# A streaming encoder layer: weights in DRAM by partition, and a few orders changed at the seams

## The chip, the cores and the metric

One core of one Trainium2 chip runs the kernel. The time is device microseconds of one execution; before the change it is 4539.43 us, the median of 3 runs (4534.58 to 4544.7). The profile is of one further execution, of 4533.94 us, whose span is 4532.2 us.

## The reference

One inference step of a one-layer encoder for 640 tokens (512 of a prompt, 8 x 16 of running streams), model width 2048, all in float32:

```
p  = x @ w_in                              # q, k, v of two mixers and two gates
yA = chunk-band attention; yB = windowed grouped attention
h  = LayerNorm1(alpha*x + (sigmoid(gA)*(yA@w_proj_a) + sigmoid(gB)*(yB@w_proj_b)) @ w_out)
y  = LayerNorm2(alpha*h + PEER(h))
```

PEER scores 128 x 128 product keys, takes 16 of the 16384 experts for each token and each of 8 heads, and sums gate * gelu(u_e . h) * v_e over them. `peer_u` and `peer_v` have 16384 rows of 2048 float32 (8 KB a row).

## The kernel before

**Weights as a stream.** The host puts all weights into one DRAM array `wstream` of 606 units of 128 x 2048 float32 (1 MB each). SyncE's queue (`block.sync`, L342 to L363) loads one unit after the other into two buffers `raw[0]` and `raw[1]`. Every unit is split for a product of full precision: `w_hi` is the unit rounded to float32r, and `w_lo` the rest, raw - w_hi. TensorE multiplies w_hi by mv_hi, w_hi by mv_lo and w_lo by mv_hi, and adds. The first 134 units (U_LATE) come as whole units, and GpSimd does both halves of the split (`split`, L375: one rounding, four subtractions). The last 472 transfers are half units of 128 x 1024 (236 units): ScalarE rounds each half (`split_high`, L1064), and GpSimd subtracts (`low`, L368).

**Stages in order.** Projection (34 units), gates beside the two attentions (32), the two output projections (16), `w_out` (16), layer norm, the PEER query (16), and then the experts. 384 of the 640 tokens go through all 16384 experts densely: 128 u units, which give activations, and 128 v units, which give outputs. The other 256 tokens are gathered, one row of 8 KB for each of 128 tokens at a time (1 MB), by indirect DMAs that GpSimd issues (`gather`, L395, numbered n); VectorE multiplies each with the tokens (`gather_step`, L1440). 512 gathers are needed, with four row buffers; gather n goes out once step n - 4 is done.

**The gate stage.** Before the experts, 384 x 16384 gate weights are built: in 96 steps (q = 0 to 95) TensorE multiplies one-hot matrices (L718) and beside them works off u units 8 to 19 of the experts; ScalarE copies each step's result out of PSUM (L1046), prepares the one-hots of step q + 2 (`gate_rows`, L1028), takes Gelu of a finished early unit (`early_activation`, L1002), and after every 8 steps stores 2 MB of gates to DRAM (L1055, rows of 512 B). Of the last two early units, one ends at q = 87 and one at q = 95, and each time a store follows.

**The seam.** After step 95 ScalarE waits for the last stores (L1061, L1062), then rounds units 134 and 135 in four halves, then issues the load of the first gates (`load_gates`, 768 KB) and of four early activations (`load_acts`), and goes on to the groups (`act_unit`). GpSimd's order there is: the subtractions of unit 134, gather 13, the subtractions of unit 135, gather 14, a wait for the stores, gather 15, and then for every unit (`position`) a subtraction, a gather, a subtraction, a gather. TensorE waits for the first half of w_lo of unit 134. Each later unit k needs ScalarE's rounding, which comes behind what ScalarE does before it in program order:

```
for w in range(2):
    act.wait_ge(g_stored[w], 16 + 16 * (GBLK // 2))
    act.wait_ge(act_stored[w], 16 * (N_EARLY // 2))
...
for s in range(2):
    act.wait_ge(unit_done, U_LATE - 1 + s)
    for h in range(2):
        split_high(s, 0, h)
```

**Start.** SyncE issues units 0 and 1. ScalarE issues four of eight loads of the input `x_t` (640 KB each, `load_moving`, L802), and then for each of 16 slices waits for its load, issues another (for the first four loads), and rounds the slice to mv_hi (L794); VectorE makes mv_lo (L1189). TensorE takes the slices in pairs.

**End.** After the last layer norm ScalarE adds the shift to each of 16 slices and issues its store (`store_y`, L1164), with a wait on its own semaphore between the two, and at the end waits for all stores.

Of the kernel before, what the change touches and what calls it, by code (L numbers as in the profile page):

```python
# [8 lines left out]
KT_N = D // P  # L9
# [115 lines left out]
def build(nc, x_t, wstream, u_rows, v_rows, cka, cva, ckb, cvb, rext, negs, bp_b, bs_b, sinks, lnp, lnrow, subk, consts, pt_out, y_out, n_out):  # L125
# [5 lines left out]
    with ExitStack() as ctx:  # L131
# [6 lines left out]
        def sem(name):  # L138
            return ctx.enter_context(nc.semaphore(name))
# [129 lines left out]

        mv_in = [sem(f"mv_in{q}") for q in range(KT_N // 2)]  # L270
        mvh_done, mv_ready = sem("mvh_done"), sem("mv_ready")
        const_in, tab_done = sem("const_in"), sem("tab_done")

        qkv_evac, gate_evac = sem("qkv_evac"), sem("gate_evac")
# [67 lines left out]
        @block.sync  # L342
        def _(sp):
            for s in range(2):
                sp.dma_start(raw[s][:, :], wstream[s]).then_inc(raw_full[s], 16)
            with sp.Fori(1, U_LATE // 2) as i:
                for s in range(2):
                    sp.wait_ge(split_done, 2 * i + s - 1)
                    sp.dma_start(raw[s][:, :], wstream[ds(2 * i + s, 1)].rearrange("a p c -> p (a c)")) \
                        .then_inc(raw_full[s], 16)  # L350
            for s in range(2):
                sp.wait_ge(split_done, U_LATE - 1 + s)
                for h, half in enumerate(HALVES):
                    sp.dma_start(raw[s][:, half], wstream[U_LATE + s][:, half]).then_inc(raw_half[s][h], 16)
            with sp.Fori(1, (UNITS - U_LATE) // 2) as i:
                for s in range(2):
                    for h, half in enumerate(HALVES):
                        if h == 0:
                            sp.wait_ge(low_first, 2 * i + s - 1)
                        else:  # L360
                            sp.wait_ge(split_done, U_LATE - 1 + 2 * i + s)
                        sp.dma_start(raw[s][:, half], wstream[ds(U_LATE + 2 * i + s, 1), :, half].rearrange("a p c -> p (a c)")) \
                            .then_inc(raw_half[s][h], 16)  # L363


        @block.gpsimd
# [419 lines left out]
        def _(act):  # L786
# [12 lines left out]
                    last = act.activation(cut(dst, h), acc(z, h), ACT.Copy)  # L799
                return last  # L800

            def load_moving(src, phase, after, after_last=()):  # L802

                for w in after:
                    act.wait_ge(*w)

                def load(q):
                    act.dma_start(Rt[:, 2 * q:2 * q + 2, :], src[2 * q:2 * q + 2].rearrange("k p t -> p k t")) \
                        .then_inc(mv_in[q], 16)

                for q in range(4):
                    load(q)
                for k in range(KT_N):
                    if k % 2 == 0:
                        act.wait_ge(mv_in[k // 2], 16 * phase + 16)
                        if k < 8:
                            if k == 6:
                                for w in after_last:
                                    act.wait_ge(*w)
                            load(k // 2 + 4)  # L820
                    copy_high(k)

            act.sem_inc(qkv_evac, 2)
            load_moving(x_t, 0, ())


            act.dma_start(cst[:, :], consts).then_inc(const_in, 16)
# [136 lines left out]
            def layer_norm(q, finish):  # L964
                for k in range(KT_N):
                    act.wait_ge(ln[q]["centered"], k + 1)
                    if k >= 2:
                        act.wait_ge(ln[q]["sq_used"], k - 1)
                    for (src, cols, out) in ln_parts[q]:
                        last = act.activation(sq_t[k % 2][:, cols], src(k), ACT.Square)  # L970
                    last.then_inc(ln[q]["squared"], 1)
                act.wait_ge(ln[q]["var"], 1)
                act.activation(rstd_t[:, 0:(T, N2)[q]], rstd_t[:, 0:(T, N2)[q]], ACT.Sqrt).then_inc(ln[q]["std"], 1)
                if q == 0:
                    act.sem_inc(q_evac, 2)
                for k in range(KT_N):
                    act.wait_ge(ln[q]["scaled"], k + 1)
                    finish(k, lnt[:, KT_N * (2 * q + 1) + k:KT_N * (2 * q + 1) + k + 1])
# [49 lines left out]
            def gate_rows(q):  # L1028
# [5 lines left out]
                                          scale=pick_t[0][:, tok:tok + 1])  # L1034
                last.then_inc(oh_gated, 1)

            act.sem_inc(g_evac, 2)
            early = TAIL
            for q in range(2):
                gate_rows(q)  # L1040
            for q in range(GATE_Q):
                blk, w, qq = q // 8, q // 8 % 2, q % 8
                act.wait_ge(g_full, q + 3)
                if qq == 0:
                    act.wait_ge(g_stored[w], 16 + 16 * (blk // 2))
                act.activation(g_buf[w][:, :, 4 * qq:4 * qq + 4],  # L1046
                               banks[:, 2 + q % 2, :].rearrange("p (t e) -> p e t", t=4), ACT.Copy).then_inc(g_evac, 1)
                if q + 2 < GATE_Q:
                    gate_rows(q + 2)
                if GATE_UNITS * (q + 1) >= KT_N * (early - TAIL + 1):  # L1050
                    early_activation(early, early % 2, early // 2)
                    early += 1
                if qq == 7:
                    act.wait_ge(g_evac, q + 3)
                    act.dma_start(G_s[:, :, blk, :, :].rearrange("g p e t -> p g (e t)"),  # L1055
                                  g_buf[w].rearrange("p (g e) t -> p g (e t)", e=EG)).then_inc(g_stored[w], 16)
# [3 lines left out]
            for w in range(2):  # L1060
                act.wait_ge(g_stored[w], 16 + 16 * (GBLK // 2))  # L1061
                act.wait_ge(act_stored[w], 16 * (N_EARLY // 2))  # L1062

            def split_high(s, pair, h):  # L1064

                act.wait_ge(raw_half[s][h], 16 * pair + 16)
                act.activation(w_hi[s][:, HALVES[h]], raw[s][:, HALVES[h]], ACT.Copy).then_inc(hi_late, 1)  # L1067

            def load_gates(g, q):
                act.wait_ge(w_prod, 1 + 4 * q)  # L1070
# [24 lines left out]
                act.wait_ge(unit_done, first + v + 1)  # L1095
                split_high(v % 2, (first - U_LATE) // 2 + 1 + v // 2, 1)

            for s in range(2):
                act.wait_ge(unit_done, U_LATE - 1 + s)
                for h in range(2):  # L1100
                    split_high(s, 0, h)
            def act_n_gelu_pass():
                act.activation(act_n, act_n, ACT.Gelu).then_inc(act_n_gelu, 1)

# [56 lines left out]
                    if v == 0 and g < GROUPS - 1:  # L1161
                        load_gates(g + 1, g + 1)

            def store_y(k, shift):  # L1164
                for (src, cols, out) in ln_parts[1]:
                    last = act.activation(src(k), src(k), ACT.Identity, bias=shift)
                last.then_inc(ln[1]["out"], 1)
                act.wait_ge(ln[1]["out"], k + 1)
                for (src, cols, out) in ln_parts[1]:
                    act.dma_start(y_out[k, :, cols], src(k)).then_inc(y_out_done, 16)  # L1170

            layer_norm(1, store_y)
            act.wait_ge(y_out_done, 16 * KT_N)


        @block.vector
        def _(dve):
            own = Own(dve, dve_own, dve_apart)

            dve.sem_inc(lsum_done, 1)  # L1180
# [124 lines left out]
            def layer_norm(q, between=None):  # L1305
                wide = [(cols, [out(z) for z in range(2)]) for (src, cols, out) in ln_parts[q]]
                dve.wait_ge(ln[q]["sum"], 1)
                for cols, out in wide:
                    last = dve.tensor_scalar(mean_t[:, cols], out[0], 1.0 / D, None, ALU.mult)
                own.done(last)  # L1310
                own.wait()
                parts = ln_parts[q] if q else [(lambda k: Rt[:, k, :], slice(0, T), None)]
                for k in range(KT_N):
                    for (src, cols, _) in parts:
                        last = dve.tensor_tensor(src(k), src(k), mean_t[:, cols], ALU.subtract)
                    last.then_inc(ln[q]["centered"], 1)
# [378 lines left out]
```

## Time and profile before

| what | value |
|---|---|
| median of 3 runs | 4539.43 us (4534.58 to 4544.7) |
| the profiled execution | 4533.94 us, span 4532.2 us |
| TensorE matmul busy | 4297.2 us (95%) |
| TensorE weight load busy | 4126.2 us (91%) |
| VectorE busy | 2617.9 us (58%) |
| GpSimd busy | 2637.1 us (58%) |
| ScalarE busy | 1160.6 us (26%) |
| granted TensorE clock, mean | 0.982 |
| DMA moved | 1083.77 MB, mean 239 GB/s |

Busy shares are means over stages with different limits. A matmul's end is modelled, so TensorE's 95% is not 95% of its peak. The chain of waits follows the last instruction back to what released it; the waits say who was idle and for whom; the DMA view gives for each queue its packets, its bytes and the time that its packets took as a share of 16 engines' time in the stretch asked for. q1 is SyncE's queue (the weights), q10 ScalarE's, q0 GpSimd's (the gathers).

### The profile page before, as it was taken

What the parts mean: (1) busy time and instruction counts of PE and PEld (TensorE: products, weight loads), DVE (VectorE), ACT (ScalarE), POOL (GpSimd) and SP (SyncE); (2) the same over time, 40 slices, a digit from 0 to 9 for tenths busy, and PEclk for the clock granted to TensorE, in tenths of its full rate; (3) what the DMA queues carried; (4) which work ended last, traced back from release to release, by engine and by line L of the source; (5) the groups of instructions that cost most, each with busy time, mean ns of one, the idle gap of its engine ahead of it and who ended that gap; (6) DMA issues with size and microseconds to landing.
All of it is one profiled execution on the core that took longest, in us unless ns stands there. A gap on an engine that the chain in (4) does not pass through costs nothing.

```text
span 4532.2 us, 70608 instructions
## 1 busy us (share of the span) xinstructions
PE 4297.2 (95%) x26508; PEld 4126.2 (91%) x26508; DVE 2617.9 (58%) x4232; ACT 1160.6 (26%) x2237; POOL 2637.1 (58%) x1665
## 2 busy tenths in 40 slices
PE   8999999999989999899998999999999999999997
PEld 8999888878879999799898999999999999999996
DVE  1000133344442312799996777777777777777776
ACT  1000122222231100311584222232332322322323
POOL 4444322222225455245766777787886877877873
PEclk9999999999999999999999999999999999999998
DMA  5222332322233322112588999999999999999994
GB/s 198 97 101 98 113 121 102 111 83 74 82 128 117 109 97 91 38 65 88 197 271 307 385 392 379 372 397 396 405 411 355 403 395 396 406 399 402 399 390 193
DMA packets 269132, 1083.77 MB, mean 239 GB/s; under 512 B 24560, under 2 KB 90224, under 8 KB 185328
## 3 DMA queue, kind: packets, MB, share of 16 engines
q0 software_dynamic: 74736, 544.24, 29.5%
q1 hardware_dynamic: 87264, 388.01, 23.1%
q10 hardware_dynamic: 107040, 150.53, 9.7%
q8 instruction: 28, 0.46, 0.0%
q14 instruction: 64, 0.52, 0.0%
HBM read 1020.44 MB, written 67.63 MB: 240 GB/s over the span
## 4 chain that ended last, share of the span: by engine, by line
PE 57%; DVE 15%; POOL 11%; DMA 8%; issue 7%; ACT 1%; ACTq 1%; DVEq 0%; POOLq 0%
PE banks L486 29%; PE banks L730 11%; PE banks L664 9%; POOL w_lo L372 7%; DMA work<-in_u_rows,idx_all 3%; POOL work L400 2%; DMA work<-in_v_rows,idx_all 2%; DVE mv_hi L1460 2%; DVE mv_lo L1459 2%; PE banks L555 2%; PE banks L517 2%; DMA work<-out_p 1%; DVE work L1446 1%; DMA rows_own<-in_u_rows,idx_all 1%; DVE banks L1449 1%
## 5 line engine op out<-in xcount | busy, mean ns | idle before, releaser
L372 POOL TENSOR_TENSOR w_lo<-w_raw,w_hi 128x1024 fp32r<-128x1024 f32 x472 | 1135.7, 2407 | 377.0 <-ACT w_hi L1067 366.9
L378 POOL TENSOR_SCALAR w_hi<-w_raw 128x2048 fp32r<-128x2048 f32 x134 | 281.5, 2101 | 1338.4 <-PE banks L486 1266.6
L486 PE MATMUL banks<-mv_hi,w_hi 128*128 128x256 f32 x3648 | 863.2, 318 | 65.2 <-DVE mv_lo L1189 37.3
L486 PE MATMUL banks<-mv_lo,w_hi 128*128 128x256 f32 x3648 | 835.9, 310 | 0.0
L486 PE MATMUL banks<-mv_hi,w_lo 128*128 128x256 f32 x3648 | 835.0, 310 | 0.0
L730 PE MATMUL banks<-mv_hi,w_hi 128*128 128x384 f32 x2048 | 698.7, 341 | 80.6 <-DVE work L1486 66.3
L486 PEld LDWEIGHTS banks<-mv_hi,w_hi 128*128 128x128 f32 x3648 | 652.1, 189 | 129.1 <-issue 102.3
L1067 ACT ACTIVATE w_hi<-w_raw 128x1024 fp32r<-128x1024 f32 x472 | 500.1, 1060 | 998.8 <-PE banks L730 650.8
L382 POOL TENSOR_TENSOR w_lo<-w_raw,w_hi 128x512 fp32r<-128x512 f32 x536 | 721.1, 1376 | 11.2
L664 PE MATMUL banks<-mv_hi,w_hi 128*128 128x384 f32 x2048 | 694.7, 339 | 15.8 <-POOL w_lo L372 14.1
L730 PE MATMUL banks<-mv_lo,w_hi 128*128 128x384 f32 x2048 | 693.5, 339 | 0.0
L730 PE MATMUL banks<-mv_hi,w_lo 128*128 128x384 f32 x2048 | 693.3, 339 | 0.0
L664 PE MATMUL banks<-mv_lo,w_hi 128*128 128x384 f32 x2048 | 686.2, 335 | 0.0
L664 PE MATMUL banks<-mv_hi,w_lo 128*128 128x384 f32 x2048 | 686.0, 335 | 0.0
L486 PEld LDWEIGHTS banks<-mv_lo,w_hi 128*128 128x128 f32 x3648 | 669.1, 189 | 0.0
L486 PEld LDWEIGHTS banks<-mv_hi,w_lo 128*128 128x128 f32 x3648 | 668.9, 189 | 0.0
L1446 DVE CUSTOM_DVE_ANT_0 work<-work,banks 128x2048 f32<-128x2048 f32 x191 | 435.9, 2284 | 132.6 <-DMA work<-in_u_rows,idx_all 124.9
L1449 DVE SCALAR_TENSOR_TENSOR banks<-work,subkt,banks 128x2048 f32<-128x2048 f32 x192 | 451.8, 2353 | 102.2 <-DMA work<-in_v_rows,idx_all 101.1
L730 PEld LDWEIGHTS banks<-mv_hi,w_hi 128*128 128x128 f32 x2048 | 391.5, 191 | 96.2 <-DVE work L1486 77.2
L664 PEld LDWEIGHTS banks<-mv_hi,w_hi 128*128 128x128 f32 x2048 | 386.3, 189 | 17.0 <-issue 15.7
L730 PEld LDWEIGHTS banks<-mv_hi,w_lo 128*128 128x128 f32 x2048 | 391.2, 191 | 0.0
L730 PEld LDWEIGHTS banks<-mv_lo,w_hi 128*128 128x128 f32 x2048 | 391.2, 191 | 0.0
(163 smaller groups left out, 4787.0 us busy)
## 6 DMA issues: line engine op xcount, KB each, us to landing
w_raw<-in_wstream SPq DMA_DIRECT2D x472, 512.0 KB
w_raw<-in_wstream SPq DMA_DIRECT2D x134, 1024.0 KB, 4.8
gate_matrix<-work ACTq DMA_DIRECT2D x12, 2048.0 KB
work<-gate_matrix ACTq DMA_DIRECT2D x32, 768.0 KB
out_p<-work ACTq DMA_DIRECT2D x34, 320.0 KB, 2.2
work<-out_p ACTq DMA_DIRECT2D x34, 320.0 KB, 3.3
gate_scratch<-work ACTq DMA_DIRECT2D x32, 320.0 KB, 2.2
work<-gate_scratch ACTq DMA_DIRECT2D x16, 640.0 KB, 3.9
```

The source lines that it names most:

```text
L372: pool.tensor_tensor(w_lo[s][:, part], raw[s][:, part], w_hi[s][:, part].bitcast(f32), ALU.subtract) \
L378: pool.tensor_scalar(w_hi[s][:, :], raw[s][:, :], 1.0, 0.0, ALU.mult, ALU.add).then_inc(hi_done, 1)
L382: last = pool.tensor_tensor(w_lo[s][:, part], raw[s][:, part], w_hi[s][:, part].bitcast(f32), ALU.subtract)
L400: pool.indirect_dma_start(rows_t[place(n)], None, (u_rows, v_rows)[pick // PICKS % 2], bass.IndirectOffsetOnAxis(ap=idx_all[:, pick:pick + ...
L486: last = pe.matmul(acc(dst, h), a[s][:, P * k:P * k + P], b[h][:, k, :], start=(k == k_first and n == 0), stop=(k == k_last and n == 2))
L517: last = pe.matmul(bank[:, 0:w], q_t[rows, end - P:end], k_t[rows, end - w:end], start=True, stop=True)
L555: last = pe.matmul(o, v_nat[:, P * kb + HD * hh:P * kb + HD * hh + HD], pt[:, P * c:P * c + P], start=(c == 0), stop=(c == nk - 1))
L664: last = pe.matmul(banks[:, bank, 0:N2], a[s][:, P * k:P * k + P], b[1][:, k, :], start=(k == 0 and n == 0), stop=(k == KT_N - 1 and n == 2))
L730: last = pe.matmul(banks[:, d, 0:N2], a[v % 2][:, at:at + P], b[z][:, e, :], start=(e == 0 and n == 0), stop=(e == EG - 1 and n == 2))
L1067: act.activation(w_hi[s][:, HALVES[h]], raw[s][:, HALVES[h]], ACT.Copy).then_inc(hi_late, 1)
L1446: ins = dve.tensor_tensor_reduce(rows, rows, nat, 1.0, 0.0, ALU.mult, ALU.add, act_n[:, pick % PICKS:pick % PICKS + 1])
L1449: ins = dve.scalar_tensor_tensor(nat, rows, act_n[:, pick % PICKS:pick % PICKS + 1], nat, ALU.mult, ALU.add)
```

## The change

The host transposes the stream (`ws.transpose(1, 0, 2)`), so that partition p's rows of all 606 units lie one after the other: the rows of one transfer, which were 8 KB apart, are now 606 x 8 KB = 4848 KB apart. Every load of the stream is written for that; sizes, counts and rows (8 KB, later 4 KB) stay.

The rounding of units 134 and 135 moves from behind the wait for the stores into the gate loop: unit 134 at q = 87 and unit 135 at q = 95, each behind the early activation and ahead of that step's gate store.

The 16 stores of `out_y` and the wait for them move from ScalarE to SyncE's queue.

SyncE loads unit 1 only when the second load of the input has landed. Ahead of its first slice ScalarE runs a copy of one column, which waits for a memset that VectorE does first.

```
--- before.py
+++ after.py
@@ block.sync
             for s in range(2):
-                sp.dma_start(raw[s][:, :], wstream[s]).then_inc(raw_full[s], 16)
+                if s:
+                    sp.wait_ge(mv_in[1], 16)
+                sp.dma_start(raw[s][:, :], wstream[:, s, :]).then_inc(raw_full[s], 16)
...
-                        sp.dma_start(raw[s][:, half], wstream[ds(U_LATE + 2 * i + s, 1), :, half].rearrange("a p c -> p (a c)")) \
+                        sp.dma_start(raw[s][:, half], wstream[:, ds(U_LATE + 2 * i + s, 1), half].rearrange("p a c -> p (a c)")) \
                             .then_inc(raw_half[s][h], 16)
+
+            for k in range(KT_N):
+                sp.wait_ge(ln[1]["out"], k + 1)
+                for (src, cols, out) in ln_parts[1]:
+                    sp.dma_start(y_out[k, :, cols], src(k)).then_inc(y_out_done, 16)
+            sp.wait_ge(y_out_done, 16 * KT_N)
@@ load_moving
                 for q in range(4):
                     load(q)
+                if first:
+                    act.wait_ge(blank_done, 1)
+                    act.activation(small[:, 15:16], small[:, 14:15], ACT.Copy)
@@ the gate loop of block.scalar
                 if GATE_UNITS * (q + 1) >= KT_N * (early - TAIL + 1):
                     early_activation(early, early % 2, early // 2)
                     early += 1
+                    if early >= N_EARLY - 1:
+                        for h in range(2):
+                            split_high((early - 1) % 2, 0, h)
                 if qq == 7:
                     act.wait_ge(g_evac, q + 3)
@@ behind the wait for the stores
-            for s in range(2):
-                act.wait_ge(unit_done, U_LATE - 1 + s)
-                for h in range(2):
-                    split_high(s, 0, h)
@@ the end of block.scalar
-                act.wait_ge(ln[1]["out"], k + 1)
-                for (src, cols, out) in ln_parts[1]:
-                    act.dma_start(y_out[k, :, cols], src(k)).then_inc(y_out_done, 16)
...
-            act.wait_ge(y_out_done, 16 * KT_N)
@@ block.vector
+            dve.memset(small[:, 14:15], 0.0).then_inc(blank_done, 1)
@@ kernel
-("wstream", ws)
+("wstream", ws.transpose(1, 0, 2))
```

## Rows read from the trace of the kernel before

**Rows 1.** Windows: stretch, length, busy PE, PEld, DVE, ACT, POOL, clock, DMA share, GB/s

```profile
2400.00:2500.00 100.00, 86.03 (x470) 85.40 (x471) 64.65 (x72) 34.32 (x39) 77.29 (x42) 0.90 0.93 345
...
3100.00:3300.00 200.00, 194.85 (x1110) 193.57 (x1109) 153.23 (x123) 58.18 (x69) 159.24 (x98) 0.99 1.00 402
```

**Rows 2.** Waits from 2420 to 4470 us: total us, times, longest us

```profile
DVE work L1446 <- DMA work<-in_u_rows,idx_all: 124.9, 94, 5.7
...
DVE banks L1449 <- DMA work<-in_v_rows,idx_all: 101.1, 99, 2.6
...
ACT w_hi L1067 <- DMA w_raw<-in_wstream: 3.5, 1, 3.5
```

**Rows 3.** DMA queues from 3100 to 3300 us: packets, MB, share of 16 engines

```profile
q0 software_dynamic: 7357, 53.56, 65.1%
q1 hardware_dynamic: 6698, 24.39, 32.0%
```

**Rows 4.** Chain of waits around the seam: start us, us, what

```profile
2385.50 0.06 issue
...
2397.79 8.92 DMA gate_matrix<-work
...
2420.89 2.39 POOL w_lo L372
...
2451.26 11.17 DMA work<-in_u_rows,idx_all
...
2468.41 8.63 PE banks L730 x48
```

**Rows 5.** Timeline of TensorE from 2409 us, the first instruction behind the seam

```profile
2410.49 0.69 PE L664 MATMUL banks<-mv_hi,w_hi 128*128 128x384 f32 x1 [14.11 <-POOL w_lo L372]
```

**Rows 6.** Timeline of ScalarE at step 88 and behind the store's wait

```profile
2383.70 0.60 ACT L1046 ACTIVATE work<-banks 128x512 f32<-128x512 f32 x1 [0.94 <-ACT work L1005]
...
2406.86 1.06 ACT L1067 ACTIVATE w_hi<-w_raw 128x1024 fp32r<-128x1024 f32 x1 [9.47 <-DMA gate_matrix<-work]
...
2408.83 0.45 ACTq L1081 DMA_DIRECT2D work<-early_act  x1
```

**Rows 7.** DMA queues: q10 from 2350 to 2353, both from 2356.6 to 2359.6 us

```profile
q10 hardware_dynamic: 1701, 0.87, 101.3%
...
q1 hardware_dynamic: 133, 0.51, 68.7%
q10 hardware_dynamic: 321, 0.16, 24.0%
```

**Rows 8.** The end, by line: ns min/median/max, first and last start us

```profile
L1329 DVE SCALAR_TENSOR_TENSOR work<-work,lnt x16: 614/615/619, 4513.1 to 4521.1; 128x384 f32<-128x384 f32 x16
...
L1166 ACT ACTIVATE work<-work,lnt x16: 614/614/617, 4513.8 to 4529.3; 128x384 f32<-128x384 f32 x16
...
L1170 ACTq DMA_DIRECT2D out_y<-work x16: 338/338/344, 4514.4 to 4529.9; - x16
```

**Rows 9.** Windows, the end while the stores run

```profile
4514.50:4530.00 15.50, 0.00 (x0) 0.00 (x0) 7.19 (x14) 9.22 (x15) 0.00 (x0) 0.50 0.51 184
```

**Rows 10.** Chain of waits at the start

```profile
1.30 8.61 DMA work<-in_x_t
...
10.34 1.28 ACT L794
...
12.57 9.53 DVE mv_lo L1189 x8
...
22.14 7.93 PE banks L486 x48
```

**Rows 11.** Windows at the start, GpSimd splitting in the first alone

```profile
12.57:20.87 8.30, 2.41 (x9) 2.44 (x10) 8.30 (x6) 6.39 (x19) 8.22 (x6) 1.00 1.03 403
20.87:31.75 10.88, 10.73 (x66) 10.33 (x65) 10.88 (x28) 4.60 (x12) 0.00 (x0) 1.00 0.94 336
```

**Rows 12.** Timeline of GpSimd: the split of unit 2, released by unit 0's end

```profile
35.65 1.92 POOL L378 TENSOR_SCALAR w_hi<-w_raw 128x2048 fp32r<-128x2048 f32 x1 [14.78 <-PE banks L486]
```

More of the change, by code:

```diff
@@ L271, in build @@
         mvh_done, mv_ready = sem("mvh_done"), sem("mv_ready")
+        blank_done = sem("blank_done")
         const_in, tab_done = sem("const_in"), sem("tab_done")
@@ L348, in _ @@
                     sp.wait_ge(split_done, 2 * i + s - 1)
-                    sp.dma_start(raw[s][:, :], wstream[ds(2 * i + s, 1)].rearrange("a p c -> p (a c)")) \
+                    sp.dma_start(raw[s][:, :], wstream[:, ds(2 * i + s, 1), :].rearrange("p a c -> p (a c)")) \
                         .then_inc(raw_full[s], 16)
@@ L353, in _ @@
                 for h, half in enumerate(HALVES):
-                    sp.dma_start(raw[s][:, half], wstream[U_LATE + s][:, half]).then_inc(raw_half[s][h], 16)
+                    sp.dma_start(raw[s][:, half], wstream[:, U_LATE + s, half]).then_inc(raw_half[s][h], 16)
             with sp.Fori(1, (UNITS - U_LATE) // 2) as i:
@@ L800, in evacuate, with load_moving @@
                 return last
-            def load_moving(src, phase, after, after_last=()):
+            def load_moving(src, phase, after, after_last=(), first=False):
                 for w in after:
@@ L823, in _ @@
             act.sem_inc(qkv_evac, 2)
-            load_moving(x_t, 0, ())
+            load_moving(x_t, 0, (), first=True)
             act.dma_start(cst[:, :], consts).then_inc(const_in, 16)
@@ L1035, in gate_rows, with split_high @@
                 last.then_inc(oh_gated, 1)
+            def split_high(s, pair, h):
+                act.wait_ge(raw_half[s][h], 16 * pair + 16)
+                act.activation(w_hi[s][:, HALVES[h]], raw[s][:, HALVES[h]], ACT.Copy).then_inc(hi_late, 1)
             act.sem_inc(g_evac, 2)
@@ L1062, in _ @@
                 act.wait_ge(act_stored[w], 16 * (N_EARLY // 2))
-            def split_high(s, pair, h):
-                act.wait_ge(raw_half[s][h], 16 * pair + 16)
-                act.activation(w_hi[s][:, HALVES[h]], raw[s][:, HALVES[h]], ACT.Copy).then_inc(hi_late, 1)
             def load_gates(g, q):
@@ L1162, in _, with shift_y @@
                         load_gates(g + 1, g + 1)
-            def store_y(k, shift):
+            def shift_y(k, shift):
                 for (src, cols, out) in ln_parts[1]:
@@ L1167, in store_y @@
                 last.then_inc(ln[1]["out"], 1)
-                act.wait_ge(ln[1]["out"], k + 1)
-                for (src, cols, out) in ln_parts[1]:
-                    act.dma_start(y_out[k, :, cols], src(k)).then_inc(y_out_done, 16)
-            layer_norm(1, store_y)
-            act.wait_ge(y_out_done, 16 * KT_N)
+            layer_norm(1, shift_y)
         @block.vector
         def _(dve):
+            dve.memset(small[:, 14:15], 0.0).then_inc(blank_done, 1)
             own = Own(dve, dve_own, dve_apart)
@@ L1671 @@
     arrays, args = {}, []
-    for name, arr in (("x_t", x_t), ("wstream", ws), ("u_rows", a["peer_u"]), ("v_rows", a["peer_v"]), ("cka", cka), ("cva", cva), ("ckb", ckb), ("cvb", cvb),
+    for name, arr in (("x_t", x_t), ("wstream", ws.transpose(1, 0, 2)), ("u_rows", a["peer_u"]), ("v_rows", a["peer_v"]), ("cka", cka), ("cva", cva), ("ckb", ckb), ("cvb", cvb),
                       ("rext", rext), ("negs", negs), ("bp_b", bp_b), ("bs_b", bs_b), ("sinks", sinks), ("lnp", lnp), ("lnrow", lnrow),
```

## The prediction

> **What bounds the kernel now.** I read the windows by stage first. In the expert stage, from about 2410 to 4470 us, TensorE is busy 194.85 of 200 us at a granted clock of 0.99, and the DMA engines are in use the whole time at 402 GB/s [rows 1]. Two limits lie close together there, so the waits have to say which ends last. VectorE stands 124.9 + 101.1 us for gathered rows, while ScalarE waited for a weight transfer only once, 3.5 us [rows 2]. So the weights are never late, but they share the engines with the gathers, which are: q1 takes 32.0% of the engines' time and q0 65.1% [rows 3]. Ahead of this stage the weights wait for TensorE (the split of unit 2 for 14.78 us [rows 12]); a longer transfer is hidden there.
>
> Next come the three seams in which TensorE stands. In the middle one, at 2400 us, TensorE does nothing for 14.11 us [rows 5], and the stretch around it has 86.03 of 100 us [rows 1]: the last gate store takes 8.92 us on the chain, GpSimd subtracts for the third late unit only at 2420.89, and the chain runs over GpSimd up to gather 22, which is issued at 2451.26, and reaches TensorE at 2468.41 [rows 4]. At the end, ScalarE works through 16 slices from 4513.8 to 4529.3, while VectorE had finished its own by 4521.7 [rows 8]. At the start, TensorE runs without a break only from 22.14 us [rows 10].
>
> The profiled execution (4533.94 us around a span of 4532.2) is 5.5 us under the median of the runs (4539.43). Savings are worked out in the trace and taken off the median. A difference under 0.2% (9 us) can't be told from none.
>
> **The end: 7.0 us less.** Before, a slice costs ScalarE (4529.3 - 4513.8) / 15 = 1.03 us: 0.614 for the addition, 0.338 for the store's issue, and the wait for its own result between them [rows 8]. The issue and the wait go to SyncE, whose weight loads are all done and whose 0.338 us a store fits into any spacing below. Then VectorE sets the pace: (4521.1 - 4513.1) / 15 = 0.533 us. An instruction of 0.614 us can follow at that spacing, since VectorE's own do. The last addition starts at 4513.8 + 15 x 0.533 = 4521.8 in place of 4529.3, 7.5 us earlier; if ScalarE kept 0.614 it would be 6.3. The stores then come close together: 184 GB/s at a share of 0.51 [rows 9] make 361 GB/s at full use, and 16 x 192 KB need 8.7 us in place of 8.5. Bounds 5 and 7.5, taken 7.0.
>
> **The middle: 6 us less.** Removed: four roundings behind the store's wait, which GpSimd and TensorE waited for. Moved: two to q = 87, two to q = 95, ahead of the stores.
>
> At q = 87 the two roundings, 1.06 us each [rows 6], stand ahead of the copy of step 88, which had 0.94 us of idle time before it [rows 6]. They fill that and push ScalarE by 1.2 to 2.1 us, say 1.5. The one-hots of step 90 come behind that copy, and TensorE waits there already (0.06 us on the chain at 2385.50 [rows 4]), so 1.5 us are paid in full, and the last store is issued at 2399.3 in place of 2397.79. The roundings of q = 95 cost it nothing more: the queue issues DMAs while activations run, as the load at 2408.83 beside the roundings begun at 2406.86 shows [rows 6].
>
> Now GpSimd subtracts for unit 135 at once, frees its raw buffer, and so triggers two half units and gather 14 (2 MB) some 3.5 us into the store. The trace has that collision at an earlier store: alone, 0.87 MB of it move in 3 us; beside weights and a gather 0.16 MB [rows 7]. 2 MB need 5 us at 402 GB/s, in which the store loses four fifths of its pace, 4.1 us at most. As the gather comes late I take 3. The store lands at 2399.3 + 8.92 + 3 = 2411.2 (2408.2 to 2412.3).
>
> ScalarE then first issues five loads, 2.4 us (2406.86 to the end of the one at 2408.83 [rows 6]), and rounds unit 136 by 2411.2 + 2.4 + 1.06 = 2414.7. GpSimd, whose work on units 134 and 135 and on gathers 13 and 14 is over by then, subtracts at 2414.7 in place of 2420.89: 6.2 us earlier, bounds 5 and 9. TensorE gains more at first: it starts at about 2399 and ends unit 135 near 2416 (8.63 us a unit [rows 4]), some 13 us ahead. But the chain behind the seam goes over GpSimd and gather 22 [rows 4], so the end moves by GpSimd's 6, and the rest of TensorE's lead is spent waiting there. Ends for the range: 0, if the gather stream gives nothing, and 12.6 (14.11 - 1.5), if TensorE's lead lasts.
>
> **The start: 2.5 us less.** Without unit 1 (1 MB at 403 GB/s [rows 11]) ahead of it the first input lands 2.6 us sooner, and the table load of 1.28 us [rows 10] is run while ScalarE waits, by the copy of one column. VectorE starts near 12.57 - 2.6 - 1.28 = 8.7. It doesn't keep the 3.9 us: while GpSimd splits, it starts 6 instructions in 8.30 us (1.38 each), alone 28 in 10.88 (0.39) [rows 11], and unit 1's split, some 8 us, now runs from about 14.5 to 22.7. By then VectorE has started 3 + 4 + 6 = 13 of 32 and ends near 30 in place of 31.75. TensorE can run on from its fifth slice near 21.3; its last 14 slices took 35.65 - 22.14 = 13.5 us [rows 10, 12], 0.96 each, and 12 make 11.6: the end of unit 0 comes at 32.9 in place of 35.65. Taken 2.5, bounds 0 and 5. Unit 1 is split ten microseconds before it is needed.
>
> **The layout: nothing.** Number, size and queue of transfers stay. A 4 KB row of the weights took 0.32 x 3200 / (24.39 MB / 4 KB) = 172 ns of an engine, a gathered row, drawn from anywhere in a table of 128 MB, 319 ns for 8 KB, or 160 for 4 [rows 3]. The gathers are the nearest case of rows far apart, and they aren't slower, so I take 0. The best end is those 160 ns: 7% of 32%, 2.3% of 2050 us, 47 us if DMA time alone bound the stage. The worst is the longest that the trace has for these packets, 0.687 x 48 / (0.51 MB / 4 KB) = 264 ns beside a store of short rows [rows 7]: 53% of 32%, or 350 us.
>
> **Sum:** 7.0 + 6 + 2.5 + 0 = 15.5 us; 4539.4 - 15.5 = 4524.
>
> **The rivals.** *The middle gain is given back.* The store is starved longer, or the gathers, which VectorE waits for in any case [rows 2], keep their old times. For it: DMA is full from there on [rows 1]. Against it: gathers 13 to 15 go out earlier into a stretch at 345 GB/s [rows 1]. Time: 4539.4 - 9.5 = 4530.
>
> *TensorE's lead lasts, or weight packets get shorter.* The lead is worth 6.6 us more; packets at half of the way to 160 ns up to 23 us, part of it hidden behind TensorE. For it: VectorE's waits; against it: weights alone were never late. Time about 4506.
>
> *Slower: the weight rows get in each other's way.* Its place is the expert stage, where the DMA engines have no free time. Each 1% on the 172 ns costs 0.32% of 2050 us, 6.6 us. At 174.4 ns (1.4%) it takes 9 us and hides the gain, at 178.3 (3.7%) the kernel is slower by 0.2%, and at 10% it is 66 us, 4590. For it: no transfer of this trace has rows at 4848 KB, 128 of them at once. Against it: the gathers. The Trainium skill (DMA: Bandwidth & Descriptors, "Latency and other measured facts") speaks against this layout: a row pitch of 4 MiB halved the copy rate there, while 4 MiB and 4 KiB more had the full rate, and it advises to lay tiles out contiguously. The pitch here, 303 x 16 KB, is no power of two; if it counted as one, a packet would take twice as long and the sum would be some 650 us up. No row of this trace shows it.
>
> **How the numbers follow.** Forecast 0.50 (4514 to 4536 by its own bounds), gain given back 0.22, more gain 0.16, slower 0.12. Faster by over 0.2% means under 4530.4: 0.9 of the forecast, all of the third, half of the second: 0.45 + 0.16 + 0.11 = 0.72. Within 0.2%: 0.05 + 0.11 + 0.02 of the slow case: 0.18. Slower: 0.10. The range from 4500 to 4541 leaves out the slow case beyond 4541 (about 0.11) and the far end of the gain (0.05).
>
> **What would show it.** The end: ScalarE's additions spaced 0.53 us, the stores on q1. The middle: TensorE idle for 2 to 3 us in place of 14.11, the store's landing near 2411, the subtraction for unit 136 near 2414.7, and about 6 us left of the lead at 2460. The start: TensorE in steady work from about 21 us and unit 2's split at 33. The layout: q1 at 32% for 24.4 MB in 200 us. A share of 34% would make the forecast wrong, and so would a middle in which gather 22 goes out no earlier than before.

## The result, and the profile after

The changed kernel takes 4508.5 us, the median of 8 runs (4501.88 to 4526.1); the kernel before, run on the same chip, 4533.97 us (8 runs, 4526.87 to 4544.7). The ratio is 0.995, with a 95% interval from 0.9937 to 0.9963: 22.7 us less (16.8 to 28.6). Here and below a gain in us is the ratio applied to the median of the kernel before. The ratio is estimated over the runs, not from the two medians; the medians alone would give 25.5 us here, and up to 3.4 us more or less than the stated gains in the experiments below. The forecast was 15.5 us less, in a range that holds the result. The profiled execution took 4506.47 us, its span is 4504.7 us.

One correction to the text ahead: 606 is the number of the stream's transfers (134 whole and 472 half units). The array has 134 + 236 = 370 units, so the rows of one transfer now lie 370 x 8 = 2960 KB apart, not 4848 KB. 2960 KB, 185 x 16 KB, is no power of two either.

**The expert stage.** The windows and DMA queues of the stretches of [rows 1] and [rows 3], after:

```profile
2400.00:2500.00 100.00, 88.75 (x490) 87.16 (x489) 73.29 (x79) 32.38 (x37) 73.97 (x41) 0.97 0.94 360
3100.00:3300.00 200.00, 195.30 (x1112) 193.86 (x1111) 152.73 (x122) 59.06 (x69) 160.00 (x99) 0.99 1.00 402
```

```profile
q0 software_dynamic: 7386, 53.78, 65.8%
q1 hardware_dynamic: 6662, 24.26, 31.7%
```

A weight packet takes 0.317 x 3200 / (24.26 MB / 4 KB) = 171 ns of an engine against 172, a gathered row 321 ns against 319. By the measure that the forecast watched, the layout did nothing.

**The middle.** Timeline of TensorE at the seam, its instructions that waited, against 14.11 us of waiting in [rows 5]; then GpSimd's subtraction for unit 136 and ScalarE's rounding of that unit; then the chain of waits:

```profile
2381.71 1.13 PE L727 MATMUL banks<-work,mv_hi 128*128 128x128 f32 x8 [1.42 <-ACT work L1045]
...
2394.03 0.44 PE L673 MATMUL banks<-mv_hi,w_hi 128*128 128x384 f32 x1 [1.49 <-ACT work L1017]
2412.23 0.44 PE L673 MATMUL banks<-mv_hi,w_hi 128*128 128x384 f32 x1 [1.29 <-POOL w_lo L381]
```

```profile
2409.73 2.37 POOL L381 TENSOR_TENSOR w_lo<-w_raw,w_hi 128x1024 fp32r<-128x1024 f32 x1 [2.99 <-ACT w_hi L1052]
```

```profile
2408.59 1.06 ACT L1052 ACTIVATE w_hi<-w_raw 128x1024 fp32r<-128x1024 f32 x1 [12.62 <-issue]
```

```profile
2394.01 11.01 DMA gate_matrix<-work
2405.16 8.85 DMA work<-gate_matrix
...
2448.20 18.28 PE banks L739 x96
```

TensorE's 14.11 us have become 1.49 + 1.29. The last store goes out at 2394.01, 3.8 us sooner than before; that can't be put down to the change, since the ten traces with the old seam have it between 2392.1 and 2402.2. From this store on, the subtraction for unit 136 comes after 15.7 us, against 23.1 before.

**The end.** ScalarE's additions on the chain, and SyncE's stores, against [rows 8]:

```profile
4493.75 8.55 ACT work L1177 x16
```

```profile
4494.39 8.27 SPq L371 DMA_DIRECT2D out_y<-work  x16
```

Sixteen additions of 0.615 us end within 8.55 us, so they start (8.55 - 0.615) / 15 = 0.529 us apart; the issues take 8.27 us instead of (4529.9 + 0.338 - 4514.4) = 15.8.

**The start.** TensorE's first instructions that waited; the splits on GpSimd, against [rows 12]; ScalarE's issues of the bias tables and its first copy of a result:

```profile
14.17 0.88 PE L495 MATMUL banks<-mv_hi,w_hi 128*128 128x256 f32 x2 [14.17 <-DVE mv_lo L1197]
28.70 0.56 PE L495 MATMUL banks<-mv_hi,w_hi 128*128 128x256 f32 x2 [2.25 <-DVE mv_lo L1197]
31.40 0.56 PE L495 MATMUL banks<-mv_hi,w_hi 128*128 128x256 f32 x2 [0.67 <-DVE mv_lo L1197]
48.73 0.53 PE L495 MATMUL banks<-mv_hi,w_hi 128*128 128x256 f32 x2 [1.23 <-issue]
```

```profile
16.85 7.00 POOL L387 TENSOR_SCALAR w_hi<-w_raw 128x2048 fp32r<-128x2048 f32 x1 [3.24 <-DMA w_raw<-in_wstream]
...
33.71 1.93 POOL L387 TENSOR_SCALAR w_hi<-w_raw 128x2048 fp32r<-128x2048 f32 x1 [3.92 <-PE banks L495]
```

```profile
31.31 16.27 ACTq L849 DMA_DIRECT2D bias_sample_a<-in_rext  x8
47.87 0.77 ACT L808 ACTIVATE work<-banks 128x256 f32<-128x256 f32 x2 [22.40 <-PE banks L495]
```

The split of unit 2 begins 1.94 us sooner (33.71 against 35.65). Then ScalarE is still issuing the bias tables when unit 0's result is ready, copies it at 47.87 (44.56 before), and TensorE stands 1.23 us until 48.73. The view names no releaser; by the program it needs a free bank, and the copy ends at 48.64. The copy of unit 1's result came at 49.47 before and comes at 49.36 now, that of unit 2's at 63.63 and 63.19.

### The profile page after: what moved, and what is told of

It is laid out like the page before. It is cut to its first block, busy times and chain, and to the rows that moved or that the text cites. A ratio compares the mean times of both kernels' runs of the same rounds, so it can differ in the third digit from the quotient of the medians.

```text
span 4504.7 us, 70608 instructions
## 1 busy us (share of the span) xinstructions
PE 4296.1 (95%) x26508; PEld 4125.5 (92%) x26508; DVE 2615.3 (58%) x4233; ACT 1160.1 (26%) x2238; POOL 2650.5 (59%) x1665
## 4 chain that ended last, share of the span: by engine, by line
PE 61%; DVE 12%; POOL 11%; DMA 8%; issue 7%; ACT 1%; ACTq 0%; DVEq 0%; POOLq 0%
PE banks L495 30%; PE banks L739 11%; PE banks L673 10%; POOL w_lo L381 7%; POOL work L409 2%; DMA work<-in_u_rows,idx_all 2%; DMA work<-in_v_rows,idx_all 2%; PE banks L727 2%; PE banks L564 2%; PE banks L526 2%; DMA rows_own<-in_u_rows,idx_all 1%; DVE banks L1457 1%; PE banks L534 1%; DVE work L1454 1%; DVE work L1363 1%
## 5 line engine op out<-in xcount | busy, mean ns | idle before, releaser
L387 POOL TENSOR_SCALAR w_hi<-w_raw 128x2048 fp32r<-128x2048 f32 x134 | 292.7, 2184 | 1325.7 <-PE banks L495 1254.1
L1457 DVE SCALAR_TENSOR_TENSOR banks<-work,subkt,banks 128x2048 f32<-128x2048 f32 x192 | 451.7, 2353 | 103.3 <-DMA work<-in_v_rows,idx_all 102.4
```

What stands on the lines that cost most here:

```text
L387: pool.tensor_scalar(w_hi[s][:, :], raw[s][:, :], 1.0, 0.0, ALU.mult, ALU.add).then_inc(hi_done, 1)
L1457: ins = dve.scalar_tensor_tensor(nat, rows, act_n[:, pick % PICKS:pick % PICKS + 1], nat, ALU.mult, ALU.add)
```

## The experiments

Each change stands alone on the kernel before, unless said otherwise. The runs of the kernel before beside them have medians of 4534.37 us (34 runs, first four), 4536.18 us (23 runs, next four) and 4534.05 us (27 runs, last four); intervals are 95%.

**1. The layout alone.**

```
-wstream[ds(2 * i + s, 1)].rearrange("a p c -> p (a c)")
+wstream[:, ds(2 * i + s, 1), :].rearrange("p a c -> p (a c)")
...
-("wstream", ws)
+("wstream", ws.transpose(1, 0, 2))
```

> The layout alone: wstream by partition, all else as before. The forecast's term is 0: ratio 1.000 within 0.15%, and 31.5 to 32.5% of the engines' time for q1 in 200 us of the expert stage. If the layout made the 10 us that the change gained beyond the forecast's 15.5, this kernel is 8 to 12 us faster (ratio 0.998) and the gathers are waited for less in the expert stage. If the rows got in each other's way, it is slower by more than 9 us.

4523.6 us (11 runs), ratio 0.9972 (0.9961 to 0.9983): 12.7 us less (7.7 to 17.7). The queues from 3100 to 3300 us:

```profile
q0 software_dynamic: 7386, 53.73, 65.8%
q1 hardware_dynamic: 6688, 24.38, 31.8%
```

So the part that was priced at nothing has the largest gain of the four, though the intervals overlap, and its packets are as long as before (0.318 x 3200 / 5952 = 171 ns). The other half of the expectation missed: VectorE waits no less for gathers (273.2 us from 2520 to 4380 us, all row buffers together, against 272.3 before).

**2. The rounding alone.**

```
+                    if early >= N_EARLY - 1:
+                        for h in range(2):
+                            split_high((early - 1) % 2, 0, h)
...
-            for s in range(2):
-                act.wait_ge(unit_done, U_LATE - 1 + s)
-                for h in range(2):
-                    split_high(s, 0, h)
```

> The rounding of units 134 and 135 in the gate loop alone. The forecast: 6 us faster, gather 22 issued some 6 us earlier than before when both are counted from step 95. If TensorE's lead lasts: 12 to 16 us faster (ratio 0.9965 to 0.997), with the distance still there at 4400 us. If the gather stream takes it back: 0 to 3 us.

4530.61 us (12 runs), 0.9986 (0.9976 to 0.9997): 6.3 us less (1.4 to 10.9). TensorE's instructions that waited at the seam:

```profile
2384.98 1.13 PE L718 MATMUL banks<-work,mv_hi 128*128 128x128 f32 x8 [1.42 <-ACT work L1033]
2397.25 0.44 PE L664 MATMUL banks<-mv_hi,w_hi 128*128 128x384 f32 x1 [1.46 <-ACT work L1005]
2416.12 0.44 PE L664 MATMUL banks<-mv_hi,w_hi 128*128 128x384 f32 x1 [1.95 <-POOL w_lo L372]
```

The chain there goes on over GpSimd to gather 22:

```profile
2443.13 2.40 POOL w_lo L372
2445.69 10.96 DMA work<-in_u_rows,idx_all
```

From the last store's issue to that of gather 22, the nine traces with the old rounding (run 7 left out) have 53.5 us (53.48 to 53.56); the four with the new one have 48.4, 48.1, 47.7 and 47.0. That is 5.7 us, of which the 1.42 at step 88 go off: 4.3 us.

**3. The stores alone.**

```
@@ block.sync
+            for k in range(KT_N):
+                sp.wait_ge(ln[1]["out"], k + 1)
+                for (src, cols, out) in ln_parts[1]:
+                    sp.dma_start(y_out[k, :, cols], src(k)).then_inc(y_out_done, 16)
+            sp.wait_ge(y_out_done, 16 * KT_N)
```

> The last stores on the weights' queue alone. From the last v unit's end to the end of the span 39.4 us before, 32 us here: 7.0 to 7.5 us faster whatever the rest does. A rival that puts the surplus here has none to show: the chain behind the last unit is the same in all kernels.

4528.57 us (12 runs), 0.9988 (0.9977 to 1.0): 5.4 us less (0 to 10.4). The end of the chain:

```profile
4510.72 8.55 ACT work L1172 x16
```

In each of the four traces with the stores on SyncE, the last of them is issued 7.94 us after the first; in the others 15.47 or 15.48. The 7.5 us are in the trace to a hundredth; the runs alone would not show them with certainty.

**4. The start alone.**

```
             for s in range(2):
+                if s:
+                    sp.wait_ge(mv_in[1], 16)
...
+                if first:
+                    act.wait_ge(blank_done, 1)
+                    act.activation(small[:, 15:16], small[:, 14:15], ACT.Copy)
```

> Unit 1 behind the second input, and the one-column copy, alone. The forecast's term is 2.5 us. By the trace of the changed kernel TensorE ends unit 0 1.9 us earlier, stands 1.2 us at unit 2 for ScalarE's evacuation, which comes behind slow issues of the bias tables, and keeps 0.45 us from there: ratio 1.000 within 0.1%, and the same 1.2 us stall here.

4535.0 us (12 runs), 0.9997 (0.9985 to 1.0009): 1.4 us less, from 6.8 less to 4.1 more. The trace is as in the changed kernel:

```profile
14.23 0.87 PE L489 MATMUL banks<-mv_hi,w_hi 128*128 128x256 f32 x2 [14.23 <-DVE mv_lo L1196]
...
48.48 0.53 PE L489 MATMUL banks<-mv_hi,w_hi 128*128 128x256 f32 x2 [0.74 <-issue]
```

ScalarE's copies of unit 2's result begin at 62.92 in place of 63.63. One pair of traces does not carry this, but all of them do: the ten with the old start have it at 62.99 to 64.03 (mean 63.56), the four with the new one at 62.42 to 63.19 (mean 62.86). So 0.7 us are left.

The four parts make 12.7 + 6.3 + 5.4 + 1.4 = 25.8 us, against 22.7 for the whole; within the noise of some 5 us on each, they add up. The next eight runs ask what in the layout gains.

**5. Only the late half units by partition**, in an array of their own (pitch 1888 KB).

```
-wstream[ds(U_LATE + 2 * i + s, 1), :, half].rearrange("a p c -> p (a c)")
+wlate[:, ds(2 * i + s, 1), half].rearrange("p a c -> p (a c)")
...
-("wstream", ws)
+("wstream", ws[:U_LATE]), ("wlate", ws[U_LATE:].transpose(1, 0, 2))
```

> The kernel before, with only the 236 late units (the half units of 512 KB that run beside the gathers) lying by partition, in a DRAM array of their own, rows of a transfer 236 x 8 = 1888 KB apart; the first 134 units keep their old layout. Theory A (the whole gain of the layout, 12.7 us, is made where weights and gathers share the DMA engines): 9 to 13 us faster than before. Theory B (a good part of it comes from the first 134 units, whose 1 MB transfers run beside other loads): 0 to 6 us faster. Theory C (it is no property of the layout, only of where arrays happen to lie in DRAM): any figure, without relation to the layouts of this series.

4531.92 us (12 runs), 0.9983 (0.9972 to 0.9994): 7.7 us less (2.7 to 12.7). It gains, but whether as much as the whole layout can't be told.

**6. Each late half unit as one block of 512 KB.**

```
+wlate[ds(2 * i + s, 1), h].rearrange("a p c -> p (a c)")
...
+("wlate", ws[U_LATE:].reshape(UNITS - U_LATE, P, 2, D // 2).transpose(0, 2, 1, 3))
```

> The kernel before, with each late half unit as one contiguous block of 512 KB in an array of its own (rows of 4 KB one behind the other, where before 4 KB were read and 4 KB skipped); the first 134 units as before. Theory A1 (rows that lie close together are what costs): no gain, 0 +- 4 us, or up to 10 us slower, since the rows lie closer still. Theory A2 (the skipping of every other 4 KB is what costs, and the layout gains only because neighbours in DRAM are read soon after): 9 to 13 us faster, like the layout by partition.

4524.43 us (8 runs), 0.997 (0.9959 to 0.9981): 13.6 us less (8.6 to 18.6). Rows that lie closer than ever gain as much as rows 2960 KB apart, so neither distance nor nearness is what gains.

**7. The late units by partition, rows exactly 4 MiB apart.**

```
+("wlate", np.pad(ws[U_LATE:].transpose(1, 0, 2), ((0, 0), (0, 512 - UNITS + U_LATE), (0, 0))))
```

> The kernel before, with the late units by partition and each partition's rows padded to 512 units, so that the rows of a transfer lie exactly 4 MiB apart. If a pitch that is a power of two makes rows meet in one place of the DRAM, as the Trainium skill has it (DMA: Bandwidth & Descriptors, Latency and other measured facts), packets of 4 KB take up to twice their 172 ns, q1's share rises from 32% towards 60%, and the kernel is slower by 20 to several 100 us. If the distance alone counts and its value doesn't, it is 9 to 13 us faster than before, as with a pitch of 1888 KB.

5078.06 us (5 runs), 1.12 (1.1183 to 1.1218): 544 us more. The queues from 3100 to 3300 us; the window from 2520 to 4380 us (the kernel before has TensorE busy 1792.87 us, a DMA share of 0.99 and 393 GB/s there); and the waits from 2420 to 4470 us, against [rows 2]:

```profile
q0 software_dynamic: 5624, 40.95, 52.0%
q1 hardware_dynamic: 5004, 18.20, 34.2%
```

```profile
2520.00:4380.00 1860.00, 1519.64 (x8039) 1497.13 (x8040) 1114.61 (x1153) 424.21 (x508) 1143.84 (x699) 0.90 0.89 311
```

```profile
DVE work L1446 <- DMA work<-in_u_rows,idx_all: 341.3, 159, 10.9
...
DVE banks L1449 <- DMA work<-in_v_rows,idx_all: 223.2, 106, 4.4
...
ACT w_hi L1067 <- DMA w_raw<-in_wlate: 92.0, 42, 10.3
```

A weight packet takes 0.342 x 3200 / (18.20 MB / 4 KB) = 246 ns, 43% more. What suffers most are the gathers: VectorE waits 564.5 us for those of [rows 2], 226.0 before. TensorE's granted clock is 0.90 in the window, 0.99 before, so some of the loss runs over the clock.

**8. The changed kernel with the old layout.**

```
-("wstream", ws.transpose(1, 0, 2))
+("wstream", ws)
```

> The changed kernel with the stream laid out by unit, as before: rounding, stores and start are changed, the layout is not. If the parts add up, 6.3 + 5.4 + 0 = 11.7 us faster than before (10 to 16, the sum of their terms in the forecast being 15.5), and 9 to 13 us slower than the changed kernel. If the layout gains only by what the other parts free, or the other parts only beside the layout, it is near the changed kernel or near the kernel before.

4521.99 us (10 runs), 0.9967 (0.9954 to 0.998): 15.0 us less than before (9.1 to 20.9). The other parts make 6.3 + 5.4 + 1.4 = 13.1 alone, so they add up. Seen from the changed kernel the layout is worth 22.7 - 15.0 = 7.7 us, less than the 9 to 13 that were expected and than the 12.7 of run 1, but not beyond the noise.

**9. The control: two arrays, the old layout in both.**

```
+wlate[ds(2 * i + s, 1), :, half].rearrange("a p c -> p (a c)")
...
+("wstream", ws[:U_LATE]), ("wlate", ws[U_LATE:])
```

> The control: the kernel before, its late 236 units in a DRAM array of their own, but laid out by unit as before, so that nothing changes but where the arrays lie. Theory A (the layout within a transfer makes the gain of the runs with a late array, 6 to 13 us): 0 +- 4 us against before. Theory C (the place of the array, not the layout, makes it): 6 to 13 us faster than before, like those.

4535.44 us (11 runs), 1.0003 (0.9993 to 1.0013): no difference. So it is not the place of the array.

**10. The rows 4 MiB and 4 KB apart.**

```
+wlate[:, ds(4 * i + 2 * s + h, 1)].rearrange("p a c -> p (a c)")
...
+np.pad(ws[U_LATE:].transpose(1, 0, 2).reshape(P, 2 * (UNITS - U_LATE), D // 2), ((0, 0), (0, 1025 - 2 * (UNITS - U_LATE)), (0, 0)))
```

> The late units by partition, padded so that the rows of a transfer lie 4 MiB and 4 KB apart (1025 rows of 4 KB), against the run with exactly 4 MiB, which was 12% slower than before. If the value of the pitch decides (a power of two makes rows meet), the 4 KB undo all of that: 0 to 13 us faster than before, packets near 172 ns. If it is the distance of 4 MiB or the 512 MB that the array spans, it stays slow: over 200 us slower.

4524.81 us (9 runs), 0.9975 (0.9962 to 0.9987): 11.3 us less (5.9 to 17.2). The queues from 3100 to 3300 us:

```profile
q0 software_dynamic: 7376, 53.73, 65.5%
q1 hardware_dynamic: 6650, 24.22, 31.8%
```

4 KB more of pitch take 12% away. The packet is back at 172 ns.

**11. Only the first 134 units by partition.**

```
+wstream[:, ds(2 * i + s, 1), :].rearrange("p a c -> p (a c)")
...
+("wstream", ws[:U_LATE].transpose(1, 0, 2)), ("wlate", ws[U_LATE:])
```

> The kernel before with only the first 134 units by partition (pitch 134 x 8 = 1072 KB), the late ones by unit in their own array. If the late units make the gain alone: 0 +- 4 us. If the first units make the part that the run with the late ones alone (6 to 8 us of 12 to 13) left: 4 to 7 us faster. Their transfers wait for TensorE in the trace before, so the first is likelier.

4531.12 us (11 runs), 0.9996 (0.9985 to 1.0006): 1.8 us less, from 6.8 less to 2.7 more. No gain shows. These loads are not what the stages ahead of the experts wait for: in this trace SyncE stands 2251.0 us until GpSimd has split a unit and its buffer is free, and the split of unit 2 itself waited for TensorE [rows 12].

**12. The changed kernel, with its late half units as blocks of 512 KB.**

```
-wstream[:, ds(U_LATE + 2 * i + s, 1), half].rearrange("p a c -> p (a c)")
+wlate[ds(2 * i + s, 1), h].rearrange("a p c -> p (a c)")
...
+("wstream", ws[:U_LATE].transpose(1, 0, 2)), ("wlate", ws[U_LATE:].reshape(UNITS - U_LATE, P, 2, D // 2).transpose(0, 2, 1, 3))
```

> The changed kernel with the late half units as contiguous blocks of 512 KB in their own array, the first 134 units by partition as in the change. If contiguous halves are worth as much as the layout by partition (13 and 12 us against before): the same as the changed kernel, 22 to 26 us faster than before. If the two gains come from different places (first units by partition, late ones contiguous) and add: 5 us faster than the changed kernel, 28 to 31 us faster than before.

4510.46 us (6 runs), 0.9951 (0.9938 to 0.9964): 22.2 us less (16.3 to 28.1), the same as the changed kernel. The two layouts gain about the same and do not add up, and no run beats the change.

**Where the layout's gain shows in the traces.** A transfer lands in 16 steps, which the trace records. The table has the mean time in us from the start of a transfer's issue to its last step, from 2520 to 4380 us, over some 400 transfers of each kind (those with at least 14 of the steps on record); the mean packet in ns; and the time in us from the issue of gather 22 to that of the last weight transfer. Late half units by unit (4 KB read, 4 KB skipped) stand above the first line, the layouts that gain between the lines, rows 4 MiB apart below both:

```
run                weights  gathers   4 KB packet  8 KB packet   gather 22 to last weights
before              7.78     9.34       172.6        320.3        2002.2
2 rounding          7.79     9.35       173.1        319.5        1997.3
3 stores            7.83     9.37       173.1        319.7        2000.1
4 start             7.89     9.47       173.2        320.3        2007.2
8 all but layout    7.81     9.41       172.5        320.0        2001.7
9 two arrays        7.85     9.37       172.7        320.1        2005.3
11 first units      7.77     9.36       172.1        320.1        1999.5
---------------------------------------------------------------------
1 layout            7.72     9.31       173.2        319.1        1993.0
5 late units        7.59     9.33       171.9        320.3        2000.9
6 blocks            7.59     9.26       171.1        320.2        1998.1
10 4 MiB and 4 KB   7.64     9.26       172.8        320.1        1997.1
the change          7.64     9.28       172.7        319.6        1992.0
12 the best         7.58     9.31       170.4        319.7        1993.7
---------------------------------------------------------------------
7 4 MiB            12.58    15.87       241.1        327.7        2525.5
```

Above the first line the means are 7.82, 9.38, 172.8, 320.0 and 2001.9; between the lines 7.63, 9.29, 172.0, 319.8 and 1995.8. In the mean weights land 0.19 and gathers 0.09 us sooner, and in both columns each of the six traces between the lines lies under each of the seven above, though the packets are as long (within 0.5%). Two traces alone would not show it: a mean of 400 transfers is uncertain by some 0.07 us. The stretch from gather 22 to the last weights is 6 us shorter in the mean, with overlap, and TensorE stands 3 us less in the window (61.7 to 67.8 us against 65.1 to 68.8). So this goes with the gain; that it makes all of it is not shown. The clock hardly differs: averaged over all runs of each kernel, the granted clock is 0.9815 to 0.9822 in runs 1, 5, 6 and 10, and 0.9815 to 0.9817 in the kernel before beside them. Which property of the old layout delays the landings is not settled: all the layouts that gain end the pattern of 4 KB read and 4 KB skipped within one transfer, but nothing was run that has this pattern alone at another size.

## Why the prediction was right, and where it was wrong

**The layout: nothing.** This step failed. The forecast priced the layout by the length of a packet, with the gathers as the nearest case, and took 0, with 47 us as the best end. The packets did keep their length, q1 is at 31.7% where "q1 at 32%" was named as the sign, and the layout alone still gains 12.7 us (7.7 to 17.7), the late half units all of it that can be told (runs 5, 9 and 11). What goes with the gain is when a transfer lands: weights and gathers land 0.1 to 0.2 us sooner, with packets as long as before.

VectorE's waits for gathered rows don't show where the gain passes. [rows 2], and the forecast with it, have three of the four row buffers; the fourth, `rows_own`, stands in lines of its own. From 2420 to 4470 us, the fourth before, then all four after:

```profile
DVE rows_own L1446 <- DMA rows_own<-in_u_rows,idx_all: 60.7, 30, 20.9
...
DVE banks L1449 <- DMA rows_own<-in_v_rows,idx_all: 30.9, 34, 1.9
```

```profile
DVE work L1454 <- DMA work<-in_u_rows,idx_all: 111.9, 98, 5.8
...
DVE banks L1457 <- DMA work<-in_v_rows,idx_all: 102.4, 106, 2.6
...
DVE rows_own L1454 <- DMA rows_own<-in_u_rows,idx_all: 40.8, 29, 6.9
...
DVE banks L1457 <- DMA rows_own<-in_v_rows,idx_all: 33.7, 32, 3.0
```

The three buffers go from 226.0 to 214.3 us, and 20.9 us of the fourth's before are one wait at the seam. From 2520 to 4380 us, behind the seam, all four make 272.3 us before and 268.8 after; over all traces they are 270.1 to 277.7 us with the old layout and 267.8 to 274.6 with those that gain. That is little and overlaps, so where the gain passes is open.

**The slower rival** was real, at another pitch. At 2960 KB the kernel gets no slower; at exactly 4 MiB the kernel loses 544 us. The rule of the Trainium skill that the forecast weighed (DMA: Bandwidth & Descriptors, "Latency and other measured facts") says that a row pitch of 4 MiB halves a copy's rate and 4 KiB more restore it: runs 7 and 10 agree in both, though a packet grows by 43% here, not 100%. The rival's price, 6.6 us for each 1% on the packet, would give 43 x 6.6 = 284 us; 544 were measured. Again the packet is the wrong measure: gathers, whose packets grow by 2%, land after 15.87 instead of 9.34 us. The first of a gather's 16 steps comes after 7.4 us in both kernels; from the first to the last it is 8.5 us instead of 2.0.

**The middle: 6 us.** Right: 6.3 us (1.4 to 10.9) by run 2, 4.3 by the traces. The stall at step 88 is 1.42 us where 1.5 was said, TensorE's idle time 2.8 us where 2 to 3 was. From the store's issue the forecast counted 2414.7 - 2399.3 = 15.4 us to the subtraction for unit 136, and it is 15.7. Inside, one term was well sized and one was missing. The store takes 11.01 us on the chain, 2.1 more than before, where 3 was taken for the collision; in the four traces with the new rounding it takes 11.0 to 12.8 us, 2.8 more in the mean than the 8.9 of the other ten. The load of the first gates was not counted: the DMA engines are now full when it goes out (a share of 1.02 from 2400 to 2420 us), and it takes 8.85 us on the chain. From issue to landing it is 7.5 to 8.9 us in those four traces, 4.1 to 4.6 in the ten. VectorE, which needs these gates, begins its products 20.0 us after the store's issue (2414.04), against 24.6 before (2422.36). In the changed kernel this, and not gather 22, lies on the chain; in run 2 gather 22 does. Either way TensorE's lead is spent as the forecast said, in waiting. TensorE's windows behind the seam show it, before and after:

```profile
2430.00:2440.00 10.00, 10.00 (x60) 10.00 (x59) 10.00 (x11) 5.84 (x8) 9.53 (x5) 1.00 1.01 417
2440.00:2450.00 10.00, 10.00 (x59) 10.00 (x58) 7.69 (x9) 5.87 (x7) 9.63 (x6) 1.00 0.95 335
```

```profile
2430.00:2440.00 10.00, 5.89 (x25) 5.90 (x26) 8.96 (x11) 5.72 (x7) 8.39 (x5) 0.83 0.83 281
2440.00:2450.00 10.00, 6.06 (x31) 5.74 (x30) 9.63 (x10) 2.42 (x3) 9.51 (x5) 0.89 1.00 404
```

There it is busy 5.89 and 6.06 of 10 us, where before it was busy all of the 20 us. So the rival of more gain did not come about, though its 4506 is near the result: neither does the lead last, nor are weight packets shorter.

**The end: 7.0 us.** Right: VectorE's pace, 0.533 us by rounded rows, was named as the new one, and the additions start 0.529 us apart. From the first store's issue to the last the change is 15.47 to 7.94 us.

**The start: 2.5 us.** Too much: 0.4 us of it is left at 63 us (0.7 in the mean of the traces), and the runs show none. The chain through unit 0 was nearly right (unit 2's split at 33.71 where 33 was said), though GpSimd's rounding of unit 1 beside VectorE took 7.00 us instead of about 2, VectorE ended at 31.34 instead of 30, and TensorE was in no steady work from 21 us: it waits 2.25 us at 28.70 and 0.67 at 31.40. The step that failed is one that the forecast left out: ScalarE's issues of the bias tables end no sooner (47.58 us, against 44.27), so its copy of the first result is late, TensorE waits for a bank, and three quarters of the gain go. The work that was taken to be out of the way was next in line.

**The sum.** 15.5 us were forecast and 22.7 measured. The terms were 7.0, 6, 2.5 and 0; by the single runs they measured 5.4, 6.3, 1.4 and 12.7. The difference is the layout, whose gain is 7.7 or 12.7 us by the two ways to take it. The time itself, 4508.5 us, lies further under the forecast's 4524 than the layout explains, since the kernel before has 4533.97 us over eight runs where the forecast had 4539.43 over three. The direction was right for reasons that hold, the end and the middle. That a term put at 0 did not carry the time out of the range is due to the range's width, and so partly luck.

## What to carry to other kernels

Where all DMA engines are in use, judge a layout by a run of its own, and in the trace by how soon its transfers land and how far apart the first and the last step of a landing lie, not by the length of a packet: here one layout gained 0.3% and another lost 12% of the kernel, with packets that told nothing of the one and half of the other. Rows exactly 4 MiB apart are the case to keep away from; 4 KB of padding, or each transfer as one block, was enough. A control with the same arrays in the old layout shows that it is the layout. When a start-up step is made faster, look at what the engine next in line is doing just then.

## What was not expected of the hardware

Eight transfers for the bias tables kept ScalarE's queue for 16.27 us in the changed kernel and 12.66 us before. Most of it is the first of the eight, whose issue alone takes 9.91 us (7.22 before); the other seven take 0.6 to 1.1 us each, and an issue of an `out_p` store 0.34 to 0.39 us. Why the first one takes so long is open.

The granted clock follows the pause at the seam. From 2400 to 2410 us it was 0.50 before, its lower level (1.2 GHz), while TensorE stood, and 0.68 in the 10 us behind, a mean of both levels; after, it is 1.00 (2.4 GHz) in both; the kernel after has its lower clock in the two windows above (0.83 and 0.89), where TensorE now waits. So removing the pause gives some of the clock back and loses some of it 20 us later: from 2400 to 2500 it is 0.97 against 0.90 [rows 1]. Averaged over all runs of a kernel, it is 0.983 to 0.984 in the four kernels with the new rounding and 0.981 to 0.982 in the others but run 7.

The first 134 units' packets of 8 KB are longer with rows 2960 KB apart: 378 and 379 ns in the mean from 100 to 2000 us (run 1 and the change), against 354 to 363 in all other traces, those with rows 1072 KB apart among them (361 and 362 in runs 11 and 12). No effect on the time shows: these two have the last gate store at 2399.3 and 2394.0 us, inside the range of the others, and run 11 has no gain or loss.
